# A four-layer backbone on eight cores: x laid out by channels on the host, half of y stored by channels

## The diff under test

The host lays x out as two halves, each 128 partitions by 8 chunks by 512 tokens, and `x_fm` takes the same order, so that eight DMAs of 512 KB (two chunks of one half each) write it in place. The 16 transposes, their 16 copies out of PSUM and their tiles in the arena are gone; squares and norms of layer 0 wait for the DMA of their chunk pair. At the end the first half of the tokens is scaled in place by VectorE, with g_final per partition and a factor row `rs_t[0]`, and stored by channels as y0 (the host turns it back); its mean square is the full one of 512 columns. The second half keeps its eight transposing tiles, four before ff2 tile 15 and four behind it, and is stored as y1.

```diff
-    x_in = din("x", [T, D])
+    x_in = din("x", [2, 128, KC * 512])
-    y_out = dout("y", [T, D])
+    y0_out = dout("y0", [128, KC * 512])
+    y1_out = dout("y1", [T // 2, D])
-        x_fm = sb("x_fm", [128, KC, T])
+        x_fm = sb("x_fm", [128, 2, KC, 512])
-        YT = [(t, cg) for t in range(4) for cg in range(2)] + [(t, cg) for cg in range(2) for t in range(4, 8)]
+        YT = [(t, cg) for cg in range(2) for t in range(4, 8)]
...
# TensorE
             q.wait_ge(ident_ld.pre(0))
-            for i in range(8):
-                x_tile(i)
+            q.wait_ge(d_ones.pre(0))
             mean_square(0, 0, 0)
...
                 k_first(l)
-                if l == 0:
-                    for i in range(8, 16):
-                        x_tile(i)
-                else:
+                if l:
                     mean_square(l, 0, 1)
                 proj_fm(l, "q", ("q", l), p_q, range(4))
...
                     if i == 13:
-                        if l + 1 < depth:
-                            mean_square(l + 1, 0, 0)
-                        else:
-                            mean_square_by_tokens(0)
-                    if i > 13 and l == depth - 1:
-                        for k in range(8) if i == 14 else range(8, 12):
+                        mean_square(l + 1, 0, 0)
+                    if i == 15 and l == depth - 1:
+                        for k in range(4):
                             y_tile(k)
...
-            y_tile(12)
+            y_tile(4)
             mean_square_by_tokens(1)
-            for i in range(13, 16):
+            for i in range(5, 8):
                 y_tile(i)
# ScalarE
                 elif l == 0:
-                    q.wait_ge(ev_head(14 if c < 4 else 15) if h else ev_head(6 if c < 4 else 7))
+                    q.wait_ge(x_ld[h * 4 + c // 2].pre(0))
...
-                act(sq_t[c], x_fm[:, c, half(h)], AF.Square).then_inc(a_sq.sem, 1)
+                act(sq_t[c], x_fm[:, h, c, :], AF.Square).then_inc(a_sq.sem, 1)
...
-            for t in range(4):
-                x_copy(t, a_ev)
...
-                    for t in range(4, NT):
-                        x_copy(t, a_x1)
...
                 else:
-                    rstd_by_tokens(0)
-                    y_copies(0)
+                    rstd(depth, 0, 0)
# VectorE
-            for t in range(4):
-                x_copy(t, d_ev)
...
-                    for t in range(4, NT):
-                        x_copy(t, d_x1)
...
                 else:
-                    x_ff(13)
-                    y_copies(0)
+                    q.wait_ge(a_rs.at(depth, 0))
+                    for c in range(KC):
+                        stt(x_fm[:, 0, c, :], x_fm[:, 0, c, :], gfin[:, c:c + 1], rs_t[0], ALU.mult, ALU.mult).then_inc(d_y0.sem, 1)
+                        if c == 3:
+                            x_ff(13)
                 x_ff(14)
                 x_ff(15)
# SyncE
-                s_.dma_start(out=x_tm[t], in_=x_in[tok(t), :]).then_inc(x_ld[t].sem, 16)
+                h, k = t // 4, t % 4
+                s_.dma_start(out=x_fm[:, h, 2 * k:2 * k + 2, :].rearrange("p c t -> p (c t)"),
+                             in_=x_in[h, :, k * 1024:(k + 1) * 1024]).then_inc(x_ld[t].sem, 16)
...
+            for k in range(4):
+                q.wait_ge(d_y0.pre(2 * k + 1))
+                s_.dma_start(out=y0_out[:, k * 1024:(k + 1) * 1024],
+                             in_=x_fm[:, 0, 2 * k:2 * k + 2, :].rearrange("p c t -> p (c t)")).then_inc(y_st.sem, 16)
             for i, (t, cg) in enumerate(YT):
                 q.wait_ge(ev_tail(i))
-                s_.dma_start(out=y_out[tok(t), half(cg)], in_=y_tm[t][:, half(cg)]).then_inc(y_st.sem, 16)
+                s_.dma_start(out=y1_out[tok(t - 4), half(cg)], in_=y_tm[t - 4][:, half(cg)]).then_inc(y_st.sem, 16)
```

More of the change, by code:

```diff
@@ L244, in build_program @@
         merged = arena[:, 5 * 4096:7 * 4096].rearrange("p (c t) -> p c t", c=8)
-        x_tm = [arena[:, i * 2048:(i + 1) * 2048].bitcast(F32) for i in range(NT)]
-        u_flat = u_fm[:].rearrange("p c t -> p (c t)")
-        y_tm = [u_flat[:, i * 2048:(i + 1) * 2048].bitcast(F32) for i in range(4)] + x_tm[0:4]
+        y_tm = [arena[:, i * 2048:(i + 1) * 2048].bitcast(F32) for i in range(4)]
         hff_lo = arena[:, 0:4 * 4096].rearrange("p (c t) -> p c t", c=16)
@@ L308, in build_program @@
         y_st = sig("y_st", step=16)
-        p_x = sig("p_x")
         p_ada, p_ada0 = sig("p_ada"), sig("p_ada0")
@@ L321, in build_program @@
         p_y = sig("p_y")
-        d_init = sig("d_init")
-        d_ev = sig("d_ev", per=len(D_EV), head=4)
-        d_x1 = sig("d_x1")
+        d_init, d_ones = sig("d_init"), sig("d_ones")
+        d_ev = sig("d_ev", per=len(D_EV))
         d_mod, d_mod0 = sig("d_mod"), sig("d_mod0")
@@ L346, in build_program @@
         d_hf, d_xf = sig("d_hf", per=64), sig("d_xf", per=16)
-        d_fin = sig("d_fin")
+        d_fin, d_y0 = sig("d_fin"), sig("d_y0")
         a_sc = sig("a_sc")
-        a_ev = sig("a_ev", per=len(A_EV), head=4)
-        a_x1 = sig("a_x1")
+        a_ev = sig("a_ev", per=len(A_EV))
         a_sq = sig("a_sq", per=32)
@@ L369, in ev @@
             return d_ev.at(l, D_EV.index((stage, i))) if (stage, i) in D_EV else a_ev.at(l, A_EV.index((stage, i)))
-        YT = [(t, cg) for t in range(4) for cg in range(2)] + [(t, cg) for cg in range(2) for t in range(4, 8)]
+        YT = [(t, cg) for cg in range(2) for t in range(4, 8)]
         def ev_tail(i):
             return (d_ev, a_ev)[i % 2].at(depth, i // 2)
-        def ev_head(i):
-            return (d_ev, a_ev)[i % 2].pre(i // 2) if i < 8 else (d_x1, a_x1)[i % 2].pre(i // 2 - 4)
         def h_idx(s):
@@ L464, in assign_ada @@
             assign(("ada", l, ng), ("ada", l, ng, 0), ("ada", l, ng, 1))
-        for i in range(8):
-            assign(("x", i))
         assign(("ms", 0, 0, 0))
@@ L537, in build_program @@
                     assign_ada(*ADA_FF2[l][i])
-        assign(("y", 12))
+        assign(("y", 4))
         assign(("ms", depth, 0, 1))
-        for i in range(13, 16):
+        for i in range(5, 8):
             assign(("y", i))
@@ L750, in y_tile @@
                 q.wait_ge(d_fin.pre(cg * 4 + 3))
-                q.wait_ge(d_xf.at(depth - 1, 8 + t // 4 * 4 + 3 if cg else 6 + t // 4))
+                q.wait_ge(d_xf.at(depth - 1, 15 if cg else 7))
                 for c4 in range(4):
-                    m = mm(ps[:, c4 * 128:(c4 + 1) * 128], x_fm[:, cg * 4 + c4, tok(t)], gdiag[cg * 4 + c4])
+                    m = mm(ps[:, c4 * 128:(c4 + 1) * 128], x_fm[:, 1, cg * 4 + c4, tok(t - 4)], gdiag[cg * 4 + c4])
                 m.then_inc(p_y.sem, 1)
[L756 to L763, removed]
             def k_first(l):
@@ L1032, in fill, with y_copies @@
                     sigmoid(l, i)
-            def y_copies(first):
-                for i in range(first + 1, first + 8, 2):
+            def y_copies():
+                for i in range(1, 8, 2):
                     t, cg = YT[i]
@@ L1038, in y_copies @@
                     q.wait_ge(a_rs.at(depth, t // 4))
-                    copy(y_tm[t][:, half(cg)], bank("y", i), rsd[:, t:t + 1]).then_inc(a_ev.sem, 1)
+                    copy(y_tm[t - 4][:, half(cg)], bank("y", i), rsd[:, t:t + 1]).then_inc(a_ev.sem, 1)
             q.wait_ge(cond_ld.pre(0))
             act(scond[:], cond_sb[:], AF.Silu).then_inc(a_sc.sem, 1)
-            def x_copy(t, done):
-                q.wait_ge(p_x.pre(t * 2 + 1))
-                copy(x_fm[:, 4:8, tok(t)], bank("x", t * 2 + 1).rearrange("p (c t) -> p c t", c=4)).then_inc(done.sem, 1)
-            for t in range(4):
-                x_copy(t, a_ev)
             for l in range(depth):
@@ L1192, in _ @@
             rstd_by_tokens(1)
-            y_copies(8)
+            y_copies()
         @block.vector
@@ L1242, in norm @@
                 else:
-                    q.wait_ge(ev_head(14 if h else 6))
-                    q.wait_ge(ev_head(15 if h else 7))
+                    q.wait_ge(x_ld[h * 4 + c // 2].pre(0))
                 k = w * 16 + h * 8 + c
@@ L1247, in norm, with y_copies @@
                     q.wait_ge(a_u.at(l, k - 2) if k > 1 else a_u.at(l - 1, k + 30))
-                tt(xn_t[c % 2], x_fm[:, c, half(h)], rs_t[h], ALU.mult).then_inc(d_xn.sem, 1)
-            def y_copies(first):
-                for i in range(first, first + 8, 2):
+                tt(xn_t[c % 2], x_fm[:, h, c, :], rs_t[h], ALU.mult).then_inc(d_xn.sem, 1)
+            def y_copies():
+                for i in range(0, 8, 2):
                     t, cg = YT[i]
@@ L1254, in y_copies @@
                     q.wait_ge(a_rs.at(depth, t // 4))
-                    copy(y_tm[t][:, half(cg)], bank("y", i), rsd[:, t:t + 1]).then_inc(d_ev.sem, 1)
+                    copy(y_tm[t - 4][:, half(cg)], bank("y", i), rsd[:, t:t + 1]).then_inc(d_ev.sem, 1)
             v_.memset(ones_mean_bf[:], 1.0 / D)
[L1258 to L1261, removed]
-            for t in range(4):
```

(27 more changed lines are left out.)

## The program it belongs to

```python
def trunk_layer(x, cond, ...):              # four layers, x is tokens x 1024 channels
    mod = (silu(cond) @ w_ada + b_ada)
    sh1, sc1, gt1, sh2, sc2, gt2 = split(mod, 6)
    u = rmsnorm(x, g_norm1) * (1 + sc1) + sh1
    xp, su, sv, q, k, v, o_pre, gate_pre, br_pre = split(u @ w_in)
    merged = ...                            # pooling, gated mixing and mLSTM branches of these
    x = x + gt1 * (merged @ w_out)
    u2 = rmsnorm(x, g_norm2) * (1 + sc2) + sh2
    return x + gt2 * (square(relu(u2 @ w_ff1)) @ w_ff2)

y = rmsnorm(x_after_four_layers, g_final)   # mean over the channels of a token
```

## The kernel as it stood

| what | value |
|---|---|
| time, median of 3 runs (lowest, highest) | 2199.2 us (2198.8, 2200.27) |
| profiled execution, span of the slowest core (core 3) | 2194.2 us |
| spans of the eight cores | 2188.8 to 2194.2 us |
| busy: TensorE, weight loads, VectorE, ScalarE | 96%, 47%, 45%, 34% |
| chain that ended last: TensorE, VectorE, DMA | 81%, 8%, 4% |
| granted TensorE clock, 20 to 45 us and 45 to 58 us | 0.61 and 0.69 |
| DMA busy share, 20 to 45, 45 to 58, 58 to 65, 65 to 75, 75 to 90 us | 1.03, 1.04, 1.05, 1.00, 0.02 |
| the 32 one-column matmuls of the last mean square of the first half | 2149.50 to 2150.30 us |
| a VectorE scalar_tensor_tensor of 128x512 f32 | 750 ns |

### One profiled run, no edit

The page is one execution under the profiler, slowest core; times in us unless marked ns, Lnnn a source line. Parts: engine busy times, 40 slices in busy tenths (PEclk is TensorE's granted clock), DMA queues, the critical chain, the costliest instruction groups (busy, mean ns, idle before and its releaser), DMA issues.

```text
span 2194.2 us, 35948 instructions; the slowest of 8 cores (2188.8 to 2194.2 us)
## 1 busy us (share of the span) xinstructions
PE 2116.0 (96%) x12500; PEld 1039.7 (47%) x12500; DVE 995.2 (45%) x2035; ACT 754.0 (34%) x1511; POOL 219.9 (10%) x420
## 2 busy tenths in 40 slices
PE   4999999999999999999999999999999999999998
PEld 2554444444454444444445544444444544444445
DVE  1387755221248785421136867532023877642111
ACT  3345425320235432531043442443013444253102
POOL 1001110111101000111100100011110100000100
PEclk7999999999999999999999999999999999999999
DMA  9638794888535554599723844477872383435512
GB/s 185 116 114 158 118 170 79 144 151 148 94 66 134 118 88 86 87 160 154 134 49 97 174 83 85 84 116 143 148 128 49 121 149 69 72 67 89 93 35 77
DMA packets 75950, 243.17 MB, mean 111 GB/s; under 512 B 10240, under 2 KB 11776, under 8 KB 75776
## 3 DMA queue, kind: packets, MB, share of 16 engines
q0 software_dynamic: 59904, 213.02, 55.5%
q1 hardware_dynamic: 15872, 27.85, 4.2%
HBM read 422.31 MB, written 12.65 MB: 198 GB/s over the span
## 4 chain that ended last, share of the span: by engine, by line
PE 81%; DVE 8%; issue 5%; DMA 4%; ACT 2%; DVEq 0%; POOL 0%; SPq 0%; ACTq 0%; POOLq 0%
PE psum L614 81%; DVE s_C L1201 2%; DMA s_arena<-x 1%; DMA s_wslot<-w_in 1%; DMA s_wslot<-w_ada 1%; DVE s_ftiles L1201 1%; DVE s_p0t L1201 1%; DVE s_arena L1208 1%; ACT s_u_fm L950 0%; ACT s_arena L950 0%; DVE s_vw_ext L1201 0%; DVE s_C L1204 0%; ACT L950 0%; DVEq L93 0%; DVE s_arena L1204 0%
## 5 line engine op out<-in xcount | busy, mean ns | idle before, releaser
L614 PE MATMUL psum<-s_u_fm,s_wslot 128*128 128x512 bf16 x4352 | 988.9, 380 | 21.0 <-DMA s_wslot<-w_in 12.4
L614 PEld LDWEIGHTS psum<-s_u_fm,s_wslot 128*128 128x128 bf16 x4352 | 418.1, 98 | 505.7 <-issue 33.3
L614 PE MATMUL psum<-s_arena,s_wslot 128*128 128x512 bf16 x2048 | 479.8, 379 | 0.0
L614 PEld LDWEIGHTS psum<-s_arena,s_wslot 128*128 128x128 bf16 x2048 | 199.1, 98 | 237.5 <-issue 0.8
L1204 DVE SCALAR_TENSOR_TENSOR s_x_fm<-psum,s_modfm,s_x_fm 128x512 f32<-128x512 f32 x128 | 95.3, 750 | 421.5 <-PE psum L614 421.5
L950 ACT ACTIVATE s_ftiles<-psum 128x512 f32<-128x512 f32 x224 | 133.6, 597 | 376.0 <-PE psum L614 375.9
L950 ACT ACTIVATE s_tmpb<-psum 128x512 bf16<-128x512 f32 x256 | 151.7, 596 | 270.7 <-PE psum L614 269.7
L614 PE MATMUL psum<-s_wslot,s_u_fm 128*128 128x512 bf16 x1024 | 232.8, 379 | 0.0
L950 ACT ACTIVATE s_ftiles<-s_x_fm 128x512 bf16<-128x512 f32 x108 | 63.5, 621 | 302.1 <-DVE s_x_fm L1204 302.1
L950 ACT ACTIVATE s_arena<-psum 128x512 bf16<-128x512 f32 x144 | 83.7, 593 | 197.4 <-PE psum L614 197.1
L614 PEld LDWEIGHTS psum<-s_wslot,s_u_fm 128*128 128x128 bf16 x1024 | 98.2, 98 | 108.3
(11 more groups left out here) (140 smaller groups left out, 1724.0 us busy)
## 6 DMA issues: line engine op xcount, KB each, us to landing
s_wslot<-w_in POOLq DMA_DIRECT2D x104, 512.0 KB, 8.2
s_wslot<-w_ff POOLq DMA_DIRECT2D x104, 512.0 KB, 7.0
s_wslot<-w_ada POOLq DMA_DIRECT2D x96, 512.0 KB, 10.4
s_wslot<-poolm POOLq DMA_DIRECT2D x36, 512.0 KB, 5.3
s_wslot<-w_branch POOLq DMA_DIRECT2D x24, 512.0 KB, 8.5
s_arena<-w_ff POOLq DMA_DIRECT2D x24, 512.0 KB, 14.8
c_out<-s_Cout SPq DMA_DIRECT2D x32, 258.0 KB, 7.7
s_wslot<-w_out POOLq DMA_DIRECT2D x16, 512.0 KB, 7.5
```

What stands on the lines that cost most here:

```text
L614: return t_.matmul(out, lhsT=lhsT, rhs=rhs, start=start, stop=stop)
```

## Forecast, written ahead of the run

The prediction took TensorE, busy 96% of the span, to bound the kernel: 2199.2 - 8.5 (start of layer 0) - 6.1 (end of the last layer) = 2184.6 us, range 2181.0 to 2191.0, faster with chance 0.93.

## On the chip

Change in run time: -0.54%.

| | before | changed |
|---|---|---|
| time, median of 13 runs each on one chip | 2199.2 us | 2188.45 us |
| ratio, 95% interval | | 0.9946 [0.9935, 0.9958] |
| spans of the eight cores in the profiled execution | 2188.8 to 2194.2 us | 2178.3 to 2187.8 us |

The account below looks back on a forecast made before the run.

Parts of the forecast that it names:

- its head: Start of the kernel, layer 0: x transposes leave TensorE's path before q and v, so v starts 8.5 us earlier.
- TensorE bounds the kernel: Whole kernel: TensorE is busy 96% of the span, so a removed matmul counts if nothing else must be waited for.
- The first half of x gains nothing: Start of layer 0: removing these transposes gains nothing, since TensorE waits for w_ada until 40 us either way.
- The q projection follows k without a wait for its weights: Layer 0: q weights are there at about 58 us, so q runs from 58 to 65, taking 7.07 us.
- The strongest way to no gain: Layer 0: late q and v weights, lower clock, q doubled by 7 us; about 2200 us (within 0.2% 0.05, slower 0.02).
- The mean square ends at 67.3 us and v starts there: Layer 0 behind q: mean square ends at 67.3 instead of 75.86 us, v's weights just in; 8.5 us gained.
- x landing at 65.2 us: Layer 0: the mean square behind q needs squares of the last x tiles, which land at 65.2 us.
- The tail, 6.1 us: Last layer: eight y tiles (7.1 us) leave TensorE, mean square costs 1.8 us instead of 0.8; 6.1 us gained.

## Review

### Why the prediction was right, and where its head was too large

**The main cause.** The time fell from 2199.2 to 2188.45 us because sixteen of the 24 transposing tiles that went had stood on TensorE's path with little else to be waited for: eight of x between the first k and q tiles of layer 0, and eight of y between two ff2 tiles of the last layer. Put back into the changed kernel at that place in the head, eight tiles of the same size lengthened the stretch from the second block of k weights (k1) to v from 17.66 to 24.35 us on the mean of the cores, and the time by 6.6 us between the two ratios. With the tail of the change alone, the stretch between the last layer's two mean squares fell from 34.37 to 28.15 us and the ratio to 0.9968 [0.9956, 0.9981]; with the head alone the ratio was 0.9964 [0.994, 0.9987].

**TensorE bounds the kernel, so its lost work counts if nothing else has to be waited for: right.** It is busy 96% of the span before and after. Its busy time fell by 17.7 us between the slowest cores of the two profiles, the time by 11.9: the eight tiles of the first half of x stood ahead of a wait for weights and gained nothing.

**The first half of x gains nothing, since TensorE waits for the modulation weights (w_ada) until 40 us either way: right that it gains nothing, wrong that the wait ends as before.** The last w_ada block was used at 41.76 us instead of 40.15 on the mean of the cores, and k's first weights at 46.95 instead of 45.49.

**The q projection follows k without a wait for its weights: right.** On core 3 the 30 k and the 32 q matmuls, two row groups with 9.2 us between them before, became one row of 62 with no idle time, and no other core waited between them either. The strongest way to no gain that the prediction named, weights late for q and a clock that falls in the wait, did not occur.

**The mean square ends at 67.3 us and v starts there, 8.5 us earlier: wrong, this is the step that failed.** v started at 71.87 on that core, and at 70.46 on the mean of the cores against 75.21 before: 4.75 us gained. The forecast took the loads of the kernel before as they were and moved only TensorE's work. But the loads moved: k1 was used at 52.80 us instead of 49.95 (54.13 instead of 49.85 on core 3). On core 3, 67.3 + 4.3, the delay of k1, is 71.6, almost the measured 71.87. On the mean of the cores the stretch from k1 to v shrank by 7.60 us, from 25.26 to 17.66, and 7.60 - 2.85 is the 4.75. Two things kept it under 8.5: the forecast was read on core 3, where TensorE waited 1.82 us for x, the longest of the eight cores (0.93 on the mean); and the k and q matmuls behind k1 took 15.8 us instead of 15.2. What the prediction said would end last, x landing at 65.2 us, was not what TensorE waited for in the end: only one core waited for the squares of x, 0.75 us.

How much the head gained is known to about 1.5 us. The profiled execution of the kernel before spans 2191.0 us on the mean of its cores, where its runs beside the experiments have a median of 2194.8; with the same head and only the tail changed, k1 was used at 51.15 and v started at 76.56, which makes the delay of k1 1.65 us and the gain 6.1. With the head alone, the mean span of the cores was 6.3 us shorter (2188.5 us, median of its runs). So the gain is 4.75 to 6.3 us, and 8.5 is too much by any of these; the time itself, 7.9 us with an interval of 2.9 to 13, is too coarse to tell.

**Why k1 came later: in part shown.** The host's layout gives each load of x 128 rows of 4 KB, 16 KB apart, where before it was one closed block of 512 KB. The fastest x load took 6.65 us instead of 4.95, and TensorE waited 4.94 us for k1 instead of 3.54. With x stored in closed blocks the landing was 5.19 us and the wait 3.80, and v started at 69.34, 1.1 us earlier; on the time this does not show (0.9938 [0.9923, 0.9953] against 0.9946 [0.9935, 0.9958]). The Trainium skill, page "DMA: Bandwidth & Descriptors", section "Latency and other measured facts", reports 207 GB/s at a row distance of 512 KiB, close to the full 214, and lower rates at larger powers of two, down to 103 at 4 MiB; it advises to pad the rows or to lay tiles out contiguously. Read on to 16 KB these rates would leave no loss, while the traces here have 6.65 against 5.19 us, so the measurement decides; the advice to lay tiles out contiguously agrees with it. The rest stays open. The first w_ada load, which waits for the first two loads of x, was issued at 10.68 us instead of 9.71, and at 10.70 with closed blocks, so the spread rows do not explain that; with closed blocks the second half of x was still issued 1.5 us later than in the kernel before. One candidate that no run separates: with no transposes ahead of the first mean square, TensorE was through with the first w_ada block earlier, so the first k weights, which take that block's slot, were issued at 20.35 us instead of 22.97 and were in flight beside w_ada loads that TensorE needed first. And two executions with the same head differed by 1.2 us in k1.

**The tail, 6.1 us: right.** 34.37 - 28.15 is 6.22 us. The full mean square costs about 1.7 us instead of 0.8, VectorE's eight operations run beside ff2, and the y0 stores are issued from 2148.62 us on, 14 us before the last ff2 tile (2162.84).

**A loss in the middle: looked for and not found.** The changed kernel took 1.7 us longer between the gate matmuls and the second mean square of layer 0, where a give-back was suspected. With the tail changed alone, and nothing ahead of that stretch, it was 1.5 us longer too, and with the head alone 0.2: executions differ by as much without the change. The profiled spans of single executions scatter enough for that, as the 2191.0 against 2194.8 us above show. So the parts are told here by stretches between marks that hold on all cores, and the whole by the ratio and by medians over runs.

### What to carry to other kernels

Work taken off the bounding engine gains its full length only if the loads ahead of it arrive as early as before: follow the first load that the engine waits for *ahead* of the removed work, not only those behind it. When the host lays out data, give each load one closed block where that is free: here it brought the first weights behind the loads about 1 us earlier, though the time did not show it. A change of layout that saves transposes can make the loads ahead of that work later. A stretch between two marks has to be compared over several cores and executions before a difference of one or two microseconds is given a cause.

### What was unexpected of the hardware

On the mean of the cores, the fastest 512 KB load of x took 6.65 to 6.84 us with its 4 KB rows 16 KB apart (three kernels) and 4.95 to 5.19 us as one block (three kernels), on eight cores loading at once.

The granted clock of the rows and the pace of the matmuls did not go together at the head. Before, TensorE was busy 10 to 11 of the first 20 us, with transposes above all, and the granted clock was then 0.50 to 0.62 from 20 to 45 us on all cores; in the change it was busy 4 to 5 us and the granted clock stayed at 1.00. Yet on core 5 the first ten k matmuls behind the wait for k1 came 0.43 us apart in both (512 columns in 0.43 us is the pace of the lower level, 1.2 GHz), and on the mean of the cores the 62 matmuls from k1 through q took 15.8 us in the change against 15.2 before, so the higher granted clock gave nothing back. From core 5 of the changed kernel, weight loads of these matmuls:

```profile
54.23 0.15 PEld L602 LDWEIGHTS psum<-s_u_fm,s_wslot 128*128 128x128 bf16 x1 [0.28 <-issue]
54.66 0.15 PEld L602 LDWEIGHTS psum<-s_u_fm,s_wslot 128*128 128x128 bf16 x1 [0.28 <-issue]
55.09 0.15 PEld L602 LDWEIGHTS psum<-s_u_fm,s_wslot 128*128 128x128 bf16 x1 [0.28 <-issue]
```

and the same core's stretch from 54 to 58 us (busy time and instructions of each engine, then the granted clock, the DMA share and GB/s):

```profile
54.00:58.00 4.00, 4.00 (x10) 1.32 (x9) 0.00 (x0) 0.00 (x0) 0.00 (x0) 1.00 1.02 235
```
